# Merge stage of a hybrid decoder step: router products between the halves of a later tile's products, additions that wait for an older tile, a third expert loaded early

## Chip, cores and metric

One core of a Trainium2 chip runs the whole step as one program. The metric is the device time of one execution, in microseconds (us). Times before are the median of three runs; one further execution was profiled.

## What is computed

The step takes 1024 prompt tokens and 64 sample tokens, 1088 rows in all, through one decoder layer: a mixer (not touched here), a layer norm, a mixture of experts and a last block. The rows are cut into nine tiles of 128 (the ninth holds the 64 sample rows). What matters here:

```python
mix, wkv1, ret1 = hybrid_mixer(...)                  # ends with y @ w_out
h = layer_norm(DEEPNORM_ALPHA * x + mix, ln1_g, ln1_b)
ffn = hier_moe(h, router_coarse_w, ...)
# in hier_moe:
cl = (xf @ router_coarse_w + router_coarse_b)        # 4 logits
fl = (xf @ router_fine_w + router_fine_b)            # 16 logits
# the best group of four experts, then the best two experts in it
y = jnp.einsum('nef,efd->nd', h * gate[..., None].astype(h.dtype), expert_w2)
```

## The kernel before, in words

The program is a row of blocks with a barrier between them: projection, mixer, **merge**, **route**, **experts**, finish. Each engine has its own instruction queue and runs it in order; semaphores (`Signal`) tie the queues together. `s.at(t)` is the count of signal `s` when tile `t` is done, `s.at(t, j)` when `j` of its steps are, so `s.at(t, 0)` means that tile `t - 1` is done.

**Merge** works tile by tile, with two buffers of everything (`u = t % 2`). For tile `t`:

- GpSimd (POOL) issues the loads of the mixer's output `yT` and of `x` (`load`), two tiles ahead, behind the power of the tile two before.
- ScalarE (ACT) makes the fp16 high half of `yT`, VectorE (DVE) the low half (`split`, both through the helper of lines 199 and 204).
- TensorE (PE) runs `mix`: two halves of 512 columns, each 8 x 3 products of 128 x 512 in fp16 (L1901), 48 in all. Each half has a PSUM bank of its own.
- VectorE adds `x` to each half (L1977), takes the statistics (L1770) and normalises (L1779 ends it), with a power from GpSimd (L1877) between. That gives `h`.
- ScalarE copies `h` to `h_rows` (L1943) and SyncE (SP) stores it (L1857).
- TensorE transposes `h` in fp32 (`turn`, L1910, 8 transposes into two banks), ScalarE copies the two banks to `hs` (L1949), and TensorE multiplies `hs` by the router's weights (`router`, L1917, 8 fp32 products of 20 columns, which the trace counts as 16).
- VectorE adds the bias and keeps the 20 logits (`logits_of`, L1968).

The order on each engine is written out by hand. On TensorE it is `mix(t + 1)`, `turn(t)`, `router(t)`: the router's products stand right behind the transposes that they need. On VectorE the additions of tile `t` wait for `turn_a.at(t, 0)`, that is for the copies of tile `t - 1`, and `logits_of(t)` stands at the end of tile `t`, ahead of the additions of the next one.

**Route** (VectorE above all) turns the logits into slots and experts. Meanwhile SyncE loads the weights of the first `ExpertWeights.early` experts (3 MB each: `w13` and `w2`, L2198 and L2199) into a ring of four slots. At its end GpSimd gathers the rows of the first four tiles of slots by index (L2194); the block ends when GpSimd is through.

**Experts** begins with the transposes of the first gathered tile (L2302). Its products wait until `ready` has counted their expert (`announce`, L2205). SyncE loads the experts between `early` and 4 once the second gather is in, then expert `e` once expert `e - 4` is done and expert `e - 1` has landed (`done_at`, L2275).

Of the kernel before, what the change touches and what calls it, by code (L numbers as in the profile page):

```python
# [59 lines left out]
NT = SEQ // P  # L60
# [141 lines left out]
def split_lo(dve, lo, x, scale, hi):  # L202

    return dve.scalar_tensor_tensor(lo, x, scale, hi, ALU.mult, ALU.subtract)  # L204
# [1562 lines left out]
def normalize(dve, s, t, base, x, stats, mv, rs, rs_done, out, g, b, eps=LN_EPS):  # L1767

    for half in range(2):
        dve.bn_stats(stats[:, 6 * half:6 * half + 6], x[:, 512 * half:512 * half + 512]).then_inc(s.sem, 1)  # L1770
    dve.wait_ge(s.sem, s.at(t, base + 2))
    dve.memset(mv[:, 3:4], 0.0)
    dve.bn_aggr(mv[:, 0:2], stats[:]).then_inc(s.sem, 1)  # L1773
    dve.wait_ge(s.sem, s.at(t, base + 3))
    dve.tensor_scalar(mv[:, 2:3], mv[:, 1:2], eps, None, ALU.add).then_inc(s.sem, 1)  # L1775
    dve.scalar_tensor_tensor(out, x, mv[:, 0:1], g, ALU.subtract, ALU.mult).then_inc(s.sem, 1)
    dve.wait_ge(s.sem, s.at(t, base + 5))
    dve.wait_ge(rs_done.sem, rs_done.at(t, 1))
    dve.scalar_tensor_tensor(out, out, rs, b, ALU.mult, ALU.add).then_inc(s.sem, 1)  # L1779


def merge(nc, soft, x_rows, shift_p, shift_s, yT_d, wo, wo_in, w_router, vec2, ident_d, ident, halves, h_rows, h_dram, logits, rc, rconst, rc_in):
# [7 lines left out]
    with ExitStack() as ctx:  # L1790
# [9 lines left out]
        def sig(name, per, by=1, primed=False):  # L1800
            return Signal(nc, ctx, "mg_" + name, per, by, primed)
# [21 lines left out]
        turn_a = sig("turn_a", 2, primed=True)  # L1823
# [3 lines left out]
        with nc.Block() as block:  # L1827

            def loop(eng, tile):

                with eng.Fori(0, NT // 2 - 1) as i:
                    for u in range(2):
                        tile(2 * i + u, u, i, True)
                tile(NT - 2, 0, NT // 2 - 1, True)
                tile(NT - 1, 1, NT // 2 - 1, False)
                tile(NT, 0, NT // 2, False)

            def pieces_of(half):
                for c in range(pieces):
                    r, cols = slice(kp * c, kp * c + kp), slice(512 * half, 512 * half + 512)  # L1840
                    yield woh[:, r, cols], wol[:, r, cols], wo[:, r, cols], pieces * half + c

            @block.sync
            def _(sp):
                for dst, src in ((gb, vec2.broadcast_to([P, 2 * D + NG + NE])), (ident, ident_d), (wr, w_router)):
                    sp.dma_start(dst[:], src).then_inc(const_in.sem, 16)


                sp.dma_start(shift_p, x_rows[SEQ:SEQ + 1]).then_inc(stored.sem, 16)
                last = x_rows[SAMPLE0:SAMPLE0 + DB * (DS + 1)].rearrange("(b t) c -> b t c", b=DB)[:, DS]  # L1850
                sp.dma_start(shift_s, last).then_inc(stored.sem, 16)
                sp.dma_start(rc[:], rconst).then_inc(rc_in.sem, 16)


                def store(t, u):
                    sp.wait_ge(rows_a.sem, rows_a.at(t))
                    sp.dma_start(h_dram[t], h_rows[:, t]).then_inc(stored.sem, 16)  # L1857
                with sp.Fori(0, NT) as t:
                    store(t, 0)
                store(NT, 0)  # L1860
                sp.wait_ge(stored.sem, 16 * (TILES + 2))
# [28 lines left out]

            @block.tensor
            def _(pe):
                def mix(t, u, i):
                    pe.wait_ge(y_lo.sem, y_lo.at(t))

                    for half in range(2):
                        for k in range(KD):
                            if isinstance(t, int) and t == 0 and k % kp == 0:
                                pe.wait_ge(wo_lo.sem, pieces * half + k // kp + 1)
                            for n, (x, w) in enumerate(((yh, woh), (yh, wol), (yl, woh))):  # L1900
                                m = nc.tensor.matmul(B[2 * u + half][:], x[u][:, k], w[:, k, 512 * half:512 * half + 512], start=(k == 0 and n == 0), stop=(k == KD - 1 and n == 2))  # L1901
                        m.then_inc(mix_p.sem, 1)

                def turn(t, u):
                    pe.wait_ge(h_d.sem, h_d.at(t))
                    for half in range(2):
                        pe.wait_ge(turn_a.sem, turn_a.at(t, 0))
                        for q in range(4):
                            k = 4 * half + q
                            m = nc.tensor.transpose(B[4 + half][:, q * P:(q + 1) * P], h[u][:, k * P:(k + 1) * P], ident[:])  # L1910
                        m.then_inc(turn_p.sem, 1)

                def router(t, u):
                    pe.wait_ge(turn_a.sem, turn_a.at(t))
                    pe.wait_ge(logit_d.sem, logit_d.at(t, 0))
                    for k in range(KD):
                        m = nc.tensor.matmul(B[6][:, 0:NG + NE], hs[u][:, k], wr[:, k], start=(k == 0), stop=(k == KD - 1))  # L1917
                    m.then_inc(router_p.sem, 1)

                router_p.prime(pe)  # L1920
                mix(0, 0, 0)
                pe.wait_ge(const_in.sem, const_in.at(0))
                with pe.Fori(0, NT // 2) as i:
                    mix(2 * i + 1, 1, i)
                    turn(2 * i, 0)
                    router(2 * i, 0)
                    mix(2 * i + 2, 0, i + 1)
                    turn(2 * i + 1, 1)
                    router(2 * i + 1, 1)
                turn(NT, 0)  # L1930
                router(NT, 0)

# [27 lines left out]
            @block.vector  # L1960
            def _(dve):
                def split(t, u):
                    dve.wait_ge(y_hi.sem, y_hi.at(t))
                    split_lo(nc.vector, yl[u][:], yT[u][:], 1.0, yh[u][:]).then_inc(y_lo.sem, 1)

                def logits_of(t):
                    dve.wait_ge(router_p.sem, router_p.at(t))
                    nc.vector.tensor_tensor(logits[:, t], B[6][:, 0:NG + NE], gb[:, 2 * D:], ALU.add).then_inc(logit_d.sem, 1)  # L1968

                def tile(t, u, i, ahead):  # L1970
                    dve.wait_ge(x_in[u].sem, (i + 1) * 16)

                    dve.wait_ge(turn_a.sem, turn_a.at(t, 0))
                    for half in range(2):
                        c = slice(512 * half, 512 * half + 512)
                        dve.wait_ge(mix_p.sem, mix_p.at(t, half + 1))
                        nc.vector.scalar_tensor_tensor(h[u][:, c], x[u][:, c], ALPHA * W_SCALE, B[2 * u + half][:], ALU.mult, ALU.add).then_inc(h_d.sem, 1)  # L1977
                    dve.wait_ge(h_d.sem, h_d.at(t, 2))
                    normalize(nc.vector, h_d, t, 2, h[u][:], stats, mv, rs[:], rs_g, h[u][:], gb[:, 0:D], gb[:, D:2 * D], LN_EPS * W_SCALE ** 2)
                    if ahead:  # L1980
                        split(t + 2, u)
                    if isinstance(t, int) and t == NT:
                        logits_of(NT - 1)
                    if not (isinstance(t, int) and t == NT - 1):
                        logits_of(t)

                logit_d.prime(dve)
                for half in range(2):
                    for hi, lo, w, c in pieces_of(half):
                        dve.wait_ge(wo_hi.sem, c + 1)  # L1990
                        split_lo(nc.vector, lo, w, W_SCALE, hi).then_inc(wo_lo.sem, 1)
                        if c % pieces == 1:
                            split(half, half)
                dve.wait_ge(const_in.sem, const_in.at(0))
                loop(dve, tile)


# [176 lines left out]
class ExpertWeights:  # L2174


    ahead = 4
    early = 2

    def __init__(self, nc, soft, ctx, arena, ws):  # L2180
        self.ws = ws.rearrange("(e c) p h w -> e p c h w", c=PER_EXPERT)
# [692 lines left out]
```

## Time and profile before

| what | value |
|---|---|
| median of 3 runs | 1526.95 us (1524.91 to 1528.55) |
| profiled execution, its own time | 1532.32 us |
| its span, first to last instruction | 1530.6 us |
| TensorE busy | 85% of the span |
| mean granted TensorE clock | 0.916 |
| merge: start of the first product, of the last addition of logits | 890.38 and 1026.73 us |
| experts: start of the first transposes | 1060.37 us |

The profile was taken on one execution; times within the program are from its span's start. A busy TensorE is not one at its peak, since the ends of its products are modelled and overlap the next ones.

### The profile page before, as it was taken

Reading aid. Unit: us, or ns where it says so; the run is one execution under the profiler, and the core shown is the slowest. Engines: PE = TensorE matmul, PEld = TensorE weight load, DVE = VectorE, ACT = ScalarE, POOL = GpSimd, SP = SyncE. Lnnn points to the kernel's source line nnn. Section 1 sums busy time; section 2 is a strip of 40 time slices with the busy share of each in tenths; the row PEclk is TensorE's granted clock in tenths of the full one; section 3 lists DMA queues with packets and bytes.
Section 4 is the critical chain, followed back from the end, with each engine's and each line's share of the span. In section 5 each row is a group of like instructions: output and inputs, shape, how many; then the busy total and the mean of one; then the engine's idle time right before and its main releaser. Section 6 shows DMA issues by size and latency. Waiting matters only on the chain. (4 is left out here: it accounts for less than half of the span.)

```text
span 1530.6 us, 31577 instructions
## 1 busy us (share of the span) xinstructions
PE 1305.1 (85%) x12172; PEld 815.9 (53%) x12173; DVE 927.6 (61%) x1544; ACT 470.3 (31%) x801; POOL 400.2 (26%) x436
## 2 busy tenths in 40 slices
PE   6999999958888788887987679963998999977987
PEld 3555566627766676676775334541554555533443
DVE  5466644437899698798896654544333433436775
ACT  3232333324443343333430132120232333322232
POOL 0022222213446346256451112201011111003231
PEclk9999999978999989999997589975999999988999
DMA  9899999972434534434400533227889895332531
GB/s 388 293 371 369 373 346 330 314 290 71 157 114 170 172 112 171 172 112 171 164 16 1 199 137 124 85 104 270 331 304 342 334 344 216 131 148 88 167 109 55
DMA packets 89579, 312.54 MB, mean 204 GB/s; under 512 B 8944, under 2 KB 25840, under 8 KB 87032
## 3 DMA queue, kind: packets, MB, share of 16 engines
q1 hardware_dynamic: 46104, 151.70, 26.5%
q0 software_dynamic: 28672, 105.66, 19.7%
q10 hardware_dynamic: 14688, 53.48, 9.6%
q8 instruction: 92, 1.51, 0.4%
q14 instruction: 23, 0.19, 0.0%
HBM read 203.59 MB, written 107.25 MB: 203 GB/s over the span
## 5 line engine op out<-in xcount | busy, mean ns | idle before, releaser
L321 PE MATMUL pj_ps<-pj_wh,pj_xh 128*128 128x448 f16 (+1 forms) x576 | 196.8, 342 | 14.4 <-DVE pj_wl L204 14.4
L321 PE MATMUL pj_ps<-pj_wl,pj_xh 128*128 128x448 f16 (+1 forms) x576 | 196.7, 341 | 0.0
L321 PE MATMUL pj_ps<-pj_wh,pj_xl 128*128 128x448 f16 (+1 forms) x576 | 196.7, 341 | 0.0
L2319 PE MATMUL ex_ps<-ex_w,ex_xh 128*128 x512 | 155.3, 386 | 8.3 <-SPq L2205 5.7
L204 DVE SCALAR_TENSOR_TENSOR pj_xT<-pj_xT 128x1024 f16<-128x1024 f32 x61 | 74.7, 1225 | 77.1 <-ACT pj_xT L199 77.1
L199 ACT ACTIVATE pj_xT<-pj_xT 128x1024 f16<-128x1024 f32 x61 | 64.3, 1055 | 134.2 <-DMA pj_xT<-in_wx 108.7
L1683 POOL TENSOR_TENSOR mx_ET<-mx_L,arena 128x256 f32<-128x256 f32 x80 | 77.0, 982 | 95.7 <-ACT mx_L L1146 85.9
L2319 PE MATMUL ex_ps<-ex_w,ex_xl 128*128 x256 | 98.4, 384 | 0.0
L2425 DVE SCALAR_TENSOR_TENSOR ex_th<-ex_th,ex_ps 128x256 f32<-128x256 f32 x32 | 13.5, 422 | 138.5 <-ACT ex_th L2383 138.5
L878 PE MATMUL mx_ps<-mx_M,mx_ET 64*64 64x64 f32 x1344 | 59.3, 242 | 38.7 <-POOL mx_ET L1683 16.8
L2625 PE MATMUL fi_gate<-h_rows,fi_hh 128*128 128x512 f16 x288 | 88.3, 389 | 1.4 <-DVE fi_hl L204 1.4
L321 PEld LDWEIGHTS pj_ps<-pj_wh,pj_xh 128*128 128x128 f16 x576 | 56.6, 98 | 59.6 <-issue 15.2
L2319 PEld LDWEIGHTS ex_ps<-ex_w,ex_xh 128*128 128x128 f16 x512 | 50.7, 99 | 64.1 <-issue 12.2
L321 PEld LDWEIGHTS pj_ps<-pj_wh,pj_xl 128*128 128x128 f16 x576 | 56.6, 98 | 45.7 <-issue 1.4
L321 PEld LDWEIGHTS pj_ps<-pj_wl,pj_xh 128*128 128x128 f16 x576 | 56.6, 98 | 45.6 <-issue 1.1
L878 PEld LDWEIGHTS mx_ps<-mx_M,mx_ET 64*64 64x64 f32 x1344 | 52.4, 153 | 51.9 <-issue 50.6
L338 POOL DMA_DIRECT2D pj_xT<-in_wx x61 | 32.4, 532 | 176.1 <-DMA ws<-pj_xT 149.2
L2335 PE MATMUL ex_ps<-arena,ex_hidh 128*128 x256 | 76.2, 379 | 1.2 <-DVE ex_hidl L204 1.2
L428 DVE SCALAR_TENSOR_TENSOR arena<-pj_ps,pj_mus 128x448 f32<-128x448 f32 x72 | 41.6, 620 | 57.4 <-PE pj_ps L321 57.4
L895 PE MATMUL mx_ps<-mx_X,mx_MT 64*64 64x64 f32 x1312 | 64.5, 244 | 12.2 <-ACT mx_X L1156 11.6
L1901 PE MATMUL mg_ps<-mg_woh,mg_yh 128*128 128x512 f16 x144 | 55.9, 388 | 15.2 <-DVE mg_yl L204 15.2
L895 PEld LDWEIGHTS mx_ps<-mx_X,mx_MT 64*64 64x64 f32 x1312 | 55.2, 156 | 22.1 <-issue 22.0
(453 smaller groups left out, 2905.5 us busy)
## 6 DMA issues: line engine op xcount, KB each, us to landing
ex_w<-ws SPq DMA_DIRECT2D x16, 2048.0 KB, 10.6
pj_xT<-in_wx POOLq DMA_DIRECT2D x61, 512.0 KB, 6.4
ws<-pj_xT POOLq DMA_DIRECT2D x61, 512.0 KB, 6.9
mx_s0T<-in_wx ACTq DMA_DIRECT2D x35, 512.0 KB, 4.8
ws<-mx_r ACTq DMA_DIRECT2D x35, 512.0 KB, 3.5
arena<-ws SPq DMA_DIRECT2D x16, 1024.0 KB, 15.5
sorted_y<-ex_y ACTq DMA_DIRECT2D x32, 512.0 KB, 6.4
proj<-arena SPq DMA_DIRECT2D x72, 224.0 KB
```

The costliest lines, as they stand in the source:

```text
L199: return act.activation(hi, x, ACT.Copy, scale=scale)
L204: return dve.scalar_tensor_tensor(lo, x, scale, hi, ALU.mult, ALU.subtract)
L321: mm = nc.tensor.matmul(bank[b][:, 0:width], x[:, m, k], packed(y, u, mixed)[:, k], start=(k == 0 and n == 0), stop=(k == KD - 1 and n == 2))
L338: pool.dma_start(raw[c % ring], wx[c]).then_inc(raw_in[c % ring], 16)
L428: nc.vector.scalar_tensor_tensor(stage[b][:, k], bank[b][:, 0:SLICE_M], 1.0 / W_SCALE, mus[:, k, s * SLICE_M:(s + 1) * SLICE_M], ALU.mult, ...
L878: m = mm(B[2 + g][c, h * HALF:(h + 1) * HALF], ET[g][c, h], M[g][c, h], start=True, stop=True)
L895: m = mm(B[4 + g][c, h * HALF:(h + 1) * HALF], MT[g][c, h], X[g][c, h], start=True, stop=True)
L1683: tt(ET[g][:], L[g][:], m, ALU.mult).then_inc(et_g.sem, 1)
L1901: m = nc.tensor.matmul(B[2 * u + half][:], x[u][:, k], w[:, k, 512 * half:512 * half + 512], start=(k == 0 and n == 0), stop=(k == KD - 1 ...
L2319: m = mm(B[u][:], a[u][:, k], w, start=(k == 0 and n == 0), stop=(k == KD - 1 and n == 2))
L2335: m = mm(B[5 + half][:], a[u][:, f], w, start=(f == 0 and n == 0), stop=(f == NF - 1 and n == 2))
L2625: m = nc.tensor.matmul(bank[:], x[:, k], w[:, k, cols], start=(k == 0 and n == 0), stop=(k == blocks - 1 and n == 2))
```

## The change

Three edits. On TensorE `router(t)` moves from behind `turn(t)` into `mix(t + 2)`, between its two halves; `turn(t)` now stands between `mix(t + 1)` and `mix(t + 2)` alone. On VectorE the additions of tile `t` wait for the copies of tile `t - 2` instead of `t - 1`, and `logits_of(t - 1)` moves into tile `t`, behind its `split`. The first two tiles are written out ahead of the loop on ScalarE and VectorE. And `early` becomes 3: one more expert is loaded in the route block, and one less behind the gathers.

```diff
             def loop(eng, tile):
 
-                with eng.Fori(0, NT // 2 - 1) as i:
+                for u in range(2):
+                    tile(u, u, 0, True)
+                with eng.Fori(1, NT // 2 - 1) as i:
...
-                def mix(t, u, i):
+                def mix(t, u, between=None):
                     pe.wait_ge(y_lo.sem, y_lo.at(t))
 
                     for half in range(2):
+                        if half == 1 and between is not None:
+                            between()
...
-                mix(0, 0, 0)
+                mix(0, 0)
                 pe.wait_ge(const_in.sem, const_in.at(0))
-                with pe.Fori(0, NT // 2) as i:
-                    mix(2 * i + 1, 1, i)
-                    turn(2 * i, 0)
-                    router(2 * i, 0)
-                    mix(2 * i + 2, 0, i + 1)
-                    turn(2 * i + 1, 1)
-                    router(2 * i + 1, 1)
+                mix(1, 1)
+                turn(0, 0)
+                with pe.Fori(0, NT // 2 - 1) as i:
+                    for u in range(2):
+                        mix(2 * i + u + 2, u, lambda: router(2 * i + u, u))
+                        turn(2 * i + u + 1, 1 - u)
+                mix(NT, 0, lambda: router(NT - 2, 0))
+                turn(NT - 1, 1)
+                router(NT - 1, 1)
                 turn(NT, 0)
                 router(NT, 0)
...
                     dve.wait_ge(x_in[u].sem, (i + 1) * 16)
-
-                    dve.wait_ge(turn_a.sem, turn_a.at(t, 0))
+                    if not (isinstance(t, int) and t < 2):
+                        dve.wait_ge(turn_a.sem, turn_a.at(t - 1, 0))
...
                     if ahead:
                         split(t + 2, u)
+                    if not (isinstance(t, int) and t == 0):
+                        logits_of(t - 1)
                     if isinstance(t, int) and t == NT:
-                        logits_of(NT - 1)
-                    if not (isinstance(t, int) and t == NT - 1):
-                        logits_of(t)
+                        logits_of(NT)
...
     ahead = 4
-    early = 2
+    early = 3
```

On TensorE in the merge's loop, before, around the end of one mix (`mg_woh` and `mg_wol` are the halves of the output weights, `ident` marks transposes, `mg_wr` the router's weights):

```order
L1901 MATMUL mg_ps<-mg_wol,mg_yh 128x512
L1901 MATMUL mg_ps<-mg_woh,mg_yl 128x512
L1905 ISA
L1907 ISA
L1910 MATMUL mg_ps<-ident,mg_h 128x128 x8
L1914 REGISTER_ALU
L1915 REGISTER_ALU
L1917 MATMUL mg_ps<-mg_wr,mg_hs 128x20 x8
L1894 REGISTER_ALU
L1901 MATMUL mg_ps<-mg_woh,mg_yh 128x512
```

Transposes, router and the next mix stand in one row. The same engine after the change, first in the middle of a mix, then at its end:

```order
L1905 MATMUL mg_ps<-mg_woh,mg_yl 128x512
L1918 ISA
L1919 REGISTER_ALU
L1921 MATMUL mg_ps<-mg_wr,mg_hs 128x20 x8
L1905 MATMUL mg_ps<-mg_woh,mg_yh 128x512
...
L1905 MATMUL mg_ps<-mg_woh,mg_yl 128x512
L1909 ISA
L1911 ISA
L1914 MATMUL mg_ps<-ident,mg_h 128x128 x8
L1896 REGISTER_ALU
L1905 MATMUL mg_ps<-mg_woh,mg_yh 128x512
```

The router's products (now L1921) have 24 products of a mix (now L1905) on either side, and a mix follows the transposes (now L1914) directly.

On SyncE at the route block and behind its end (`ex_w` and `arena` are the two parts of an expert's weights, `done_at` is read before a load that needs an old slot), the difference:

```order
-L2198 DMA ex_w<-ws 128x4x2048
-L2199 DMA arena<-ws 128x2x2048
-L2198 DMA ex_w<-ws 128x4x2048
-L2199 DMA arena<-ws 128x2x2048
-L2040 UNCONDITIONAL_BRANCH
-L2261 UNCONDITIONAL_BRANCH
```

```order
L2204 DMA ex_w<-ws 128x4x2048
L2205 DMA arena<-ws 128x2x2048
L2204 DMA ex_w<-ws 128x4x2048
L2205 DMA arena<-ws 128x2x2048
L2204 DMA ex_w<-ws 128x4x2048
L2205 DMA arena<-ws 128x2x2048
L2046 UNCONDITIONAL_BRANCH
L2267 UNCONDITIONAL_BRANCH
L2204 DMA ex_w<-ws 128x4x2048
L2205 DMA arena<-ws 128x2x2048
L2278 TENSOR_LOAD done_at
```

The first rows are those of before, two pairs ahead of the block's end (the branch); the second those of after, three pairs ahead of it and one behind.

## Rows read from the trace of the kernel before

**Rows 1.** The page, busy time of an engine, share of the span, instructions

```profile
PE 1305.1 (85%) x12172; PEld 815.9 (53%) x12173; DVE 927.6 (61%) x1544; ACT 470.3 (31%) x801; POOL 400.2 (26%) x436
```

**Rows 2.** Windows: us, busy us (count) by engine, clock, DMA share, GB/s

```profile
913.00:927.00 14.00, 13.20 (x74) 7.35 (x73) 5.98 (x12) 3.18 (x4) 2.60 (x3) 1.00 0.27 101
...
941.00:957.00 16.00, 15.20 (x77) 8.09 (x76) 8.04 (x12) 3.42 (x5) 2.59 (x3) 0.89 0.32 118
```

**Rows 3.** Timeline of TensorE: start us, us, engine line op [idle before <-releaser]

```profile
912.98 1.04 PE L1910 MATMUL mg_ps<-ident,mg_h 128*128 128x128 f32 x8
...
940.90 1.04 PE L1910 MATMUL mg_ps<-ident,mg_h 128*128 128x128 f32 x8
942.74 1.96 PE L1917 MATMUL mg_ps<-mg_wr,mg_hs 128*128 128x20 f32 x16 [0.80 <-ACT mg_hs L1949]
944.54 0.38 PE L1901 MATMUL mg_ps<-mg_woh,mg_yh 128*128 128x512 f16 x1
...
945.40 0.62 PE L1901 MATMUL mg_ps<-mg_wol,mg_yh 128*128 128x512 f16 x1
...
948.81 0.39 PE L1901 MATMUL mg_ps<-mg_woh,mg_yh 128*128 128x512 f16 x1
```

**Rows 4.** Waits of TensorE, 903 to 1013 us: us in total, times, longest

```profile
PE mg_ps L1917 <- ACT mg_hs L1949: 5.4, 7, 0.9
```

**Rows 5.** Timeline of TensorE at the end of the merge

```profile
1012.50 1.04 PE L1910 MATMUL mg_ps<-ident,mg_h 128*128 128x128 f32 x8
1014.31 1.96 PE L1917 MATMUL mg_ps<-mg_wr,mg_hs 128*128 128x20 f32 x16 [0.78 <-ACT mg_hs L1949]
1020.45 1.97 PE L1910 MATMUL mg_ps<-ident,mg_h 128*128 128x128 f32 x8 [4.17 <-DVE mg_h L1779]
1023.10 3.60 PE L1917 MATMUL mg_ps<-mg_wr,mg_hs 128*128 128x20 f32 x16 [0.67 <-ACT mg_hs L1949]
```

**Rows 6.** Timeline of VectorE: tiles 0 and 8, tile 2's low half

```profile
902.82 0.69 DVE L1977 SCALAR_TENSOR_TENSOR mg_h<-mg_x,mg_ps 128x512 f32<-128x512 f32 x1 [3.96 <-PE mg_ps L1901]
...
912.09 1.23 DVE L204 SCALAR_TENSOR_TENSOR mg_yl<-mg_yT,mg_yh 128x1024 f16<-128x1024 f32 x1 [3.88 <-ACT mg_yh L199]
...
1014.36 1.28 DVE L1977 SCALAR_TENSOR_TENSOR mg_h<-mg_x,mg_ps 128x512 f32<-128x512 f32 x2 [5.85 <-ACT mg_hs L1949]
1015.67 1.29 DVE L1770 BATCH_NORM_STATS2 mg_stats<-mg_h 128x6 f32<-128x512 f32 x2
...
1019.11 1.28 DVE L1779 SCALAR_TENSOR_TENSOR mg_h<-mg_h,mg_rs,mg_gb 128x1024 f32<-128x1024 f32 x1 [0.52 <-POOL mg_rs L1877]
```

**Rows 7.** Timeline of TensorE in the experts' stage, products right behind transposes

```profile
1079.40 1.04 PE L2302 MATMUL ex_ps<-ident,ex_x 128*128 128x128 f32 x8
1080.27 0.60 PE L2335 MATMUL ex_ps<-arena,ex_hidh 128*128 x2
```

**Rows 8.** Waits of SyncE, 1009 to 1028 us

```profile
SPq L1827 <- PEq L1827: 2.8, 1, 2.8
```

**Rows 9.** Transfers from 1027 to 1046 us

```profile
DMA packets 1600, 6.29 MB, mean 331 GB/s; under 512 B 64, under 2 KB 64, under 8 KB 1600
```

**Rows 10.** Windows between merge and experts

```profile
1030.00:1036.00 6.00, 1.30 (x4) 0.98 (x4) 3.87 (x20) 0.21 (x1) 0.00 (x0) 0.50 1.02 413
...
1045.00:1051.00 6.00, 0.84 (x18) 0.64 (x18) 5.34 (x16) 0.00 (x0) 1.07 (x1) 0.50 0.00 0
...
1054.00:1057.00 3.00, 0.00 (x0) 0.00 (x0) 0.00 (x0) 0.00 (x0) 0.69 (x1) 0.50 0.88 257
```

**Rows 11.** Timeline of GpSimd and TensorE: first gather, first transposes of the experts

```profile
1049.86 1.07 POOL L2194 DMA_INDIRECT ex_x<-h_dram,token_u  x1 [30.86 <-DVEq L2163]
...
1060.37 1.94 PE L2302 MATMUL ex_ps<-ident,ex_x 128*128 128x128 f32 x8 [13.11 <-PEq L2040]
```

**Rows 12.** Timeline of TensorE at its one wait for weights

```profile
1177.53 1.03 PE L2319 MATMUL ex_ps<-ex_w,ex_xh 128*128 x2 [5.67 <-SPq L2205]
```

**Rows 13.** Waits of SyncE, 1094 to 1112 us

```profile
SPq L2275 <- PE ex_ps L2335: 1.9, 1, 1.9
```

## The prediction

> **What bounds the kernel now.** I read the page first. TensorE is busy 85% of the span [rows 1], so what counts is where it stands still or runs slowly, and the change touches two places: the merge stage (890 to 1027 us) and the start of the experts' weight loads (1027 to 1060 us).
>
> The windows by tile come next. In a normal tile of the merge TensorE works 13.2 of 14.0 us at full clock, and VectorE only 6.0 [rows 2]. TensorE is therefore the bound there and the rest is fed in time. The timeline of TensorE shows the missing 0.8 us [rows 3]: at 940.90 the transposes of tile 2 begin, they last 1.04 us, and the router products begin only at 942.74, 0.80 us after the transposes end. The waits of TensorE give the reason and the count: seven waits of the router products (L1917) for the copies of ScalarE (L1949), 5.4 us together [rows 4]. No other wait of TensorE between the first and the last mix is of that size.
>
> The same stretch of the timeline shows one fall of the clock. Some 0.9 us after the router of tile 2 gave way to the next mix (944.54), the products run at 1.2 GHz from 945.40 to 948.81: eight products in 3.41 us, where four took 0.86 us before (944.54 to 945.40) [rows 3]; that window's granted clock is 0.89 [rows 2]. It costs 3.41 - 8 x 0.215 = 1.7 us.
>
> At the end of the stage TensorE is no longer the bound. Its last transposes before the end start at 1012.50, then it stands for 4.17 us until VectorE has normalised tile 8, and does the last transposes and router products at half clock (1.97 and 3.60 us) [rows 5]. VectorE begins the two additions of tile 8 at 1014.36, after an idle time that ended with the copy of tile 7's transposes, not with a product [rows 6].
>
> **The change part by part.**
>
> *Router products between the halves.* The number of instructions stays as it is. Per tile TensorE has 48 products at 0.216 us (10.4 us), 1.80 us of router products (942.74 to 944.54) and the transposes. After transposes that nothing has to wait for, the next products start 0.87 us later, not 1.04 (1079.40 to 1080.27 in the experts' stage) [rows 7]. So each of the seven waits gives back its idle time and the last 0.17 us of the transposes: 5.4 + 7 x 0.17 = **6.6 us**. Tile 7's router keeps its gap, and tile 8's is not touched. What hides the copies in their new place is half a mix: they take 1.1 us, and the router comes 5.2 us of products after the transposes.
>
> What is late next would be the feed. Mix of tile 2 now starts right behind the transposes of tile 0, at 912.98 + 0.87 = 913.85 [rows 3]; its low half is ready at 912.09 + 1.23 = 913.32 [rows 6]: 0.5 us to spare. From the second addition to that point tile 0 took 10.5 us (902.82 to 913.32). For tile 1 VectorE begins after 913.32 and must do both additions, so its feed is done at about 913.4 + 0.65 + 10.5 = 924.6, and mix 3 starts at 913.85 + 10.4 + 1.8 + 0.87 = 926.9: 2.3 us to spare. After that the additions start when a mix ends and the fed mix starts 0.87 + 10.4 + 1.8 + 0.87 = 13.9 us later: 3.4 us. I cost the feed at nothing; an x tile or a low half that came late would show as a wait of mix, and below 0.5 us a tile it leaves most of the gain. The addition of the logits moves behind the low half; at that point the router it needs has been over for about 3 us, so VectorE does not stand, and it takes 0.18 us.
>
> *Additions without the wait for the last transposes.* In the loop this only moves VectorE, which has time. At the end it counts. The last product before 1012.50 began 0.22 us earlier and lasts 0.38 us: mix 8 ends at 1012.66. In tile 0, where nothing held it, the second addition is one instruction of 0.69 us, right at the end of its mix [rows 6]. So tile 8's second addition can start at 1012.70, with the first done in the middle of the mix. From the statistics to the normalised tile it takes 1015.67 to 1020.39, 4.72 us [rows 6]. New end: 1012.70 + 0.72 + 4.72 = 1018.14 instead of 1020.39: **2.2 us**. The transposes and the router of tile 7 (1012.50 to about 1016.2) are still out of the way before that. The store of the last tile isn't next in line: SyncE had its landing and then waited 2.8 us more for the other engines [rows 8].
>
> *The clock.* In the tile of the fall, transposes, idle time and router products stood in one piece of 3.6 us (940.90 to 944.54). Afterwards the longest piece without 512-column products is 1.8 us. I expect no fall in the loop. The profiled run would then give back 1.7 us; whether the timed runs had the fall is not to be seen, so I count half, **0.9 us** (ends 0 and 1.7). For the last transposes I count no gain: they come after 5.6 us of little work instead of 8, and I take half clock as in rows 5.
>
> *A third expert loaded early.* The first two experts are 6.29 MB [rows 9]. They arrive at 413 GB/s, and from 1045 the DMA engines are idle until the gathers [rows 10]. One more expert is half of that, 3.15 MB, at that rate 7.6 us: it ends by 1052.6. The first gather is issued at 1049.86 and its issue takes 1.07 us [rows 11], so some 1.6 us of load lie on top of gathers that keep the DMA engines 88% busy [rows 10]; the next stage starts at 1060.37, when the gathers are in [rows 11]. Bounds: 0 and 1.6 us. The gathers have little slack on the engines, so I take **1.0 us of loss**. The Trainium skill ("DMA: Bandwidth & Descriptors", "Queues, rings and completion order") says that a DMA engine goes round its queues packet by packet; by that the gathers share with the load and are not behind it, and the sum stays as it is.
>
> The gain of it I put at nothing. TensorE waits for weights once, 5.7 us, up to 1177.5 [rows 12]. They come at the end of a chain of loads in which each starts when the one before has landed, and the chain hangs on a wait of 1.9 us, before the load of expert 5, for the products of expert 1 [rows 13]. Experts 2 to 4 may come earlier, expert 5 does not, because it needs expert 1's slot, and so neither does what follows.
>
> **Sum.** Against the profiled execution (1532.32 us): -6.6 - 2.2 - 1.7 + 1.0 = -9.5, 1522.8 us. That execution was 5.4 us above the median of the runs, for a reason that it doesn't show, so for the median I take the clock at half: 1526.95 - 6.6 - 2.2 - 0.9 + 1.0 = **1518.2 us**. I take 0.2% (3.1 us) as about what can be told from no change.
>
> **Rivals.**
>
> - *The stall moves to the feed of the mix.* Every tile then waits for its low half or for VectorE's place in line about as long as it waited for the copies, and only the end gains: 1526.95 - 2.2 - 0.9 + 1.0 = 1524.8 us. For it: 0.5 us to spare at tile 2. Against: 2 to 3 us later, and VectorE at 6 of 14 us [rows 2]. Decides if the feed takes over 13 us instead of 10.5.
> - *The gathers stand behind the whole third load*, 7.6 us late instead of 1.0: 1518.2 + 6.6 = 1524.8 us. Against: most of that load is over before the first gather is issued.
> - *The wait for weights goes*, since the chain of loads runs ahead: 1518.2 - 5.7 = 1512.5 us. Against: the 1.9 us wait before expert 5.
> - *Slower: the clock.* TensorE now turns from large to small products twice a tile. If each of the 14 turns cost a fall like the one at 945.40, that is 14 x 1.7 = 23.8 us: 1526.95 - 6.6 - 2.2 + 1.0 + 23.8 = 1543 us; from five falls on the gain is gone. Against: seven tiles with a turn of twice the length show one fall. The Trainium skill ("TensorE: Matmul & The Clock Gate", "A second HAM failure mode: psum-queue depth-cycling") tells of a clock that oscillates when TensorE pauses often between groups of products; by that rule it would go this way, though the pauses are what the change removes here.
>
> **How the numbers follow.** My forecast 76%, with its own range 1515.5 to 1521 (clock 0 to 1.7, third load 0 to 1.6, and the runs' spread of some 2 us). The expert wait gone 9%; feed 5%; gathers 5%; clock 5%. The range reaches down into the third rival and up to the edge of the first two: 1513 to 1522. Faster by over 0.2%: 76 + 9 = 85%; within 0.2%: the feed and the gathers, 10%; slower: the clock, 5%.
>
> **What would show it.** Right: no wait of the router for L1949's copies but for tiles 7 and 8; transposes 13.0 us apart instead of 14.0; granted clock 1.00 from 904 us to the end of mix 8; tile 8's additions apart, the second 0.04 us behind its mix; the merge some 10 us shorter in the profile; the stretch from the end of the merge to the first transposes of the experts 0 to 1.6 us longer; the 5.7 us wait still there. Wrong: waits of L1901's successor for the low halves, half clock after routers, or a stage of the gathers that grows by more than 2 us.

## The result, and the profile after

The changed kernel took 1511.2 us (median of 4 runs, 1507.92 to 1518.72) against 1527.75 us for the kernel before on the same chip (4 runs, 1524.91 to 1531.51): a ratio of 0.990, with a 95% interval of 0.9873 to 0.9927. It is faster, as forecast, by more than forecast: 1511.2 us lies below the range (1513 to 1522). Later comparisons gave 0.9921 [0.9902, 0.994] and 0.993 [0.9908, 0.9952]. The 17 runs of these have a median of 1514.4 us, all 21 runs of the changed kernel 1513.7 us, against 1525.5 us for 53 further runs of the kernel before. What has to be explained is thus 11 to 12 us, and apart from it why the first runs showed 16.6.

The profiled execution took 1513.71 us, with a span of 1512.0 us and a mean granted clock of 0.916. The page's busy times, which answer to [rows 1], hardly move:

```profile
PE 1302.4 (86%) x12172; PEld 818.2 (54%) x12173; DVE 926.8 (61%) x1544; ACT 470.3 (31%) x801; POOL 400.5 (26%) x436
```

TensorE works 2.7 us less, with as many instructions; what went is idle time above all. The timeline of TensorE after the change, for [rows 3] and [rows 5]; first the beginning of the loop, then the end of the merge (rows of single mix products left out):

```profile
911.71 1.04 PE L1914 MATMUL mg_ps<-ident,mg_h 128*128 128x128 f32 x8
912.58 0.38 PE L1905 MATMUL mg_ps<-mg_woh,mg_yh 128*128 128x512 f16 x1
...
917.76 1.86 PE L1921 MATMUL mg_ps<-mg_wr,mg_hs 128*128 128x20 f32 x16
919.46 0.38 PE L1905 MATMUL mg_ps<-mg_woh,mg_yh 128*128 128x512 f16 x1
...
924.64 1.04 PE L1914 MATMUL mg_ps<-ident,mg_h 128*128 128x128 f32 x8
925.51 0.38 PE L1905 MATMUL mg_ps<-mg_woh,mg_yh 128*128 128x512 f16 x1
...
1002.24 1.04 PE L1914 MATMUL mg_ps<-ident,mg_h 128*128 128x128 f32 x8
1004.06 2.25 PE L1921 MATMUL mg_ps<-mg_wr,mg_hs 128*128 128x20 f32 x16 [0.78 <-ACT mg_hs L1955]
1007.93 1.97 PE L1914 MATMUL mg_ps<-ident,mg_h 128*128 128x128 f32 x8 [1.62 <-DVE mg_h L1779]
1010.58 3.60 PE L1921 MATMUL mg_ps<-mg_wr,mg_hs 128*128 128x20 f32 x16 [0.68 <-ACT mg_hs L1955]
```

No row inside the loop carries a wait any more: the transposes give way to the next mix after 0.87 us, the router's products begin where the products before them end, and tiles follow each other every 12.93 us (911.71 to 924.64) instead of 14.0. The windows of the same execution, the program ahead of the merge, one tile, all seven, the end of the merge, and the stretch in which the clock fell before [rows 2] (us, busy us by engine, clock, DMA share, GB/s):

```profile
0.00:880.00 880.00, 754.30 (x9418) 532.41 (x9419) 618.12 (x1013) 304.27 (x516) 297.82 (x333) 0.91 0.59 212
911.70:924.60 12.90, 12.90 (x73) 7.40 (x72) 7.21 (x12) 3.17 (x4) 2.60 (x3) 1.00 0.33 123
911.70:1002.20 90.50, 90.50 (x505) 51.73 (x504) 46.38 (x77) 21.17 (x27) 17.15 (x19) 1.00 0.29 108
1002.20:1014.70 12.50, 8.90 (x49) 7.99 (x47) 5.07 (x10) 3.29 (x5) 1.52 (x1) 0.64 0.10 42
941.00:957.00 16.00, 16.00 (x90) 9.11 (x88) 8.40 (x13) 3.97 (x5) 4.47 (x6) 1.00 0.34 115
```

In the loop TensorE is busy for all of the 90.5 us, at a granted clock of 1.00; the 0.89 of before is gone. (The first row is for the last section.) The timeline of VectorE, for [rows 6], with the low half that the mix at 925.51 needs, the additions of tile 8, its normalisation, and the first operation of the route block:

```profile
921.09 1.23 DVE L204 SCALAR_TENSOR_TENSOR mg_yl<-mg_yT,mg_yh 128x1024 f16<-128x1024 f32 x1 [3.44 <-ACT mg_yh L199]
...
997.37 0.69 DVE L1983 SCALAR_TENSOR_TENSOR mg_h<-mg_x,mg_ps 128x512 f32<-128x512 f32 x1
1002.44 0.69 DVE L1983 SCALAR_TENSOR_TENSOR mg_h<-mg_x,mg_ps 128x512 f32<-128x512 f32 x1 [4.38 <-PE mg_ps L1905]
1003.16 1.29 DVE L1770 BATCH_NORM_STATS2 mg_stats<-mg_h 128x6 f32<-128x512 f32 x2
...
1006.59 1.28 DVE L1779 SCALAR_TENSOR_TENSOR mg_h<-mg_h,mg_rs,mg_gb 128x1024 f32<-128x1024 f32 x1 [0.52 <-POOL mg_rs L1879]
...
1014.71 0.19 DVE L2102 TENSOR_REDUCE rt_cmax<-logits 128x9 f32<-128x36 f32 x1 [0.32 <-PEq L1827]
```

The low half is ready at 922.32, 3.2 us ahead of its mix: the feed has room. Tile 8's second addition starts at 1002.44, 0.2 us after tile 7's transposes began behind mix 8, and the idle time before it now ends with a product of the mix, not with a copy. From the first transposes of the merge to the first operation of the route block (rt_cmax) it took 1027.23 - 912.98 = 114.25 us before (both from the trace of before) and takes 1014.71 - 911.71 = 103.0 us now.

The third expert's load meets the gathers hardly at all. Timelines of GpSimd and TensorE, for [rows 11]:

```profile
1037.35 1.07 POOL L2200 DMA_INDIRECT ex_x<-h_dram,token_u  x1 [30.87 <-DVEq L2169]
1047.68 1.94 PE L2308 MATMUL ex_ps<-ident,ex_x 128*128 128x128 f32 x8 [12.93 <-PEq L2046]
```

The queues of the transfers between 1039 and 1040.2 us (packets, MB, share of 16 engines; q1 is SyncE's loads, q0 the gathers):

```profile
q0 software_dynamic: 48, 0.20, 66.4%
q1 hardware_dynamic: 52, 0.15, 31.6%
```

Before 1039 only q1 moves data, after 1040.2 only q0. And the wait for weights [rows 12] is gone. The waits of TensorE from 880 to 1400 us (us in total, times, longest) name SPq nowhere; their rows in the merge are these:

```profile
PE mg_ps L1905 <- DVE mg_yl L204: 15.4, 1, 15.4
...
PE mg_ps L1914 <- DVE mg_h L1779: 1.6, 1, 1.6
PE mg_ps L1921 <- ACT mg_hs L1955: 1.5, 2, 0.8
```

The first is the merge's first mix, ahead of the loop. Of the seven waits of [rows 4] none is left; the two that the last row counts are those of tiles 7 and 8, which [rows 5] shows before the change.

By stages the two profiled spans differ by 18.6 us: the mixer's end 1.3, the merge 11.2, the route block 0.2, experts 7.0 and the last block -1.1. So two stages count, and the experiments ask which part of each is the change's own.

### The profile page after: what moved, and what is told of

The parts are those of the page before. It is cut to its first block and busy times, and to the rows that moved or that the text cites. A ratio compares the mean times of both kernels' runs of the same rounds, so it can differ in the third digit from the quotient of the medians.

```text
span 1512.0 us, 31539 instructions
## 1 busy us (share of the span) xinstructions
PE 1302.4 (86%) x12172; PEld 818.2 (54%) x12173; DVE 926.8 (61%) x1544; ACT 470.3 (31%) x801; POOL 400.5 (26%) x436
## 5 line engine op out<-in xcount | busy, mean ns | idle before, releaser
L1905 PE MATMUL mg_ps<-mg_woh,mg_yh 128*128 128x512 f16 x144 | 55.3, 384 | 15.4 <-DVE mg_yl L204 15.4
```

## The experiments

All ratios are against runs of the kernel before on the same chip.

**The parts alone.** `merge_only` has the two edits of the merge and two experts early; `third_only` is the kernel before with three.

```diff
 merge_only, against the changed kernel
-    early = 3
+    early = 2
 third_only, against the kernel before
-    early = 2
+    early = 3
```

> The change without its third edit (two experts loaded early, as before). Both theories: from the first transposes of the merge to the first instruction of the route 103.0 us as in the changed kernel, not 114.2. Theory A, the third early expert is what took the 5.7 us wait for weights (and the half clock behind it, 1.7 us) away: the wait at tile 12 is there again, 4 to 7 us, and the time is 1527.75 - 11.2 = 1516.5 us. Theory B, the wait depends on how late the last packets of a load land, which varies from execution to execution, and not on the third expert: no fixed wait, and the time is that of the changed kernel, 1511 us, with the same spread.

> The kernel before with three experts loaded early and nothing else. Theory A: the wait for weights at tile 12 is gone, 1527.75 - 5.7 - 1.7 = 1520.4 us. Theory B: the wait is there as before in some executions and not in others, 1524 to 1528 us. Both: from the route's first instruction to the experts' first transposes 33.0 to 34.7 us, as before or up to 1.6 us more.

`merge_only` took 1514.5 us (6 runs), ratio 0.9926 [0.990, 0.9953]; `third_only` 1527.55 us (12 runs), ratio 1.0004 [0.9981, 1.0027]. The merge's edits are all of the gain that can be measured; of the third expert neither gain nor loss can, and its interval reaches some 4 us to either side. In the waits of TensorE both still have a short one for weights, first `merge_only`:

```profile
PE ex_ps L2325 <- SPq L2211: 0.8, 1, 0.8
```

and `third_only`:

```profile
PE ex_ps L2319 <- SPq L2205: 1.1, 1, 1.1
```

So the 5.7 us of [rows 12] are down to about 1 us with the third expert alone and without it alike. The place differs: the wait of `merge_only` stands 113 us behind the first transposes of the experts, about where that of [rows 12] stands (117 us), the one of `third_only` 219 us behind them.

**The chain of loads.** In `unchained2` (two experts early) and `unchained3` (three), SyncE issues the load of expert e before it waits for the landing of expert e - 1:

```diff
-                for e in range(weights.early, AHEAD):
+                for e in range(weights.early, AHEAD - 1):
                     weights.announce(sp, e)
...
                     weights.load(sp, e)
-                    weights.announce(sp, e)
+                    weights.announce(sp, e - 1)
+                weights.announce(sp, NE - 1)
```

> The changed kernel with two experts loaded early, and SyncE issues the load of expert e as soon as expert e - 4 is done, ahead of waiting for the landing of expert e - 1. If the wait at tile 12 comes from the chain in which each load starts after the landing of the one before: no wait for weights although only two experts are early, 1511 us or some us less. If it comes from what the DMA engines can carry: the wait stays at 4 to 7 us, 1516 us.

> The changed kernel (three experts early), with the load of expert e issued as soon as expert e - 4 is done, ahead of waiting for the landing of expert e - 1. If the wait for weights comes from the chain of loads whose last packets land now earlier, now later: no wait in the profile, and the mean wait of the profiles so far with the chain (0 to 2.6 us, about 1 us) is saved: 1513 us, not to be told from the changed kernel by its interval. If freer loads only take the DMA engines from the gathers: a wait elsewhere, 1514 us or more.

1515.23 us (6 runs), ratio 0.9928 [0.9905, 0.9951], and 1511.85 us (6 runs), ratio 0.9925 [0.9901, 0.9949]. Neither profile has a wait for weights: expert 8 landed 105.5 and 106.8 us after the experts' stage began, where TensorE needs it at about 111.5. But no gain over the chained versions can be measured: 0.9928 beside 0.9926, 0.9925 beside 0.993.

**Four experts early.** `fourth` is the changed kernel with `early = 4`.

```diff
-    early = 3
+    early = 4
```

> The changed kernel with four experts loaded early: 3.15 MB more, which at 413 GB/s end at about 45 + 2 x 7.6 = 60 us where the gathers begin at 51 and end at 59.6. If the load shares the DMA engines with the gathers (the term of the prediction, sized too large for the third expert): the experts' first transposes come 4 to 8 us later after the route's start (33.0 to 37 to 41 us), and the time is 1515 to 1519 us. If the gathers are limited by their own issue: 33 to 34 us, and 1511 us.

1518.46 us (10 runs), ratio 0.9967 [0.9946, 0.9988]: 4 us of the gain are lost by the median beside `merge_only` on the same chip, 6 us by the ratios. The waits of TensorE show where:

```profile
PE ex_ps L2308 <- PEq L2046: 18.7, 1, 18.7
```

and the queues between 1036 and 1048 us, while the gathers run:

```profile
DMA packets 1243, 4.70 MB, mean 392 GB/s; under 512 B 96, under 2 KB 96, under 8 KB 1243
...
q1 hardware_dynamic: 667, 2.60, 54.3%
q0 software_dynamic: 576, 2.10, 44.0%
```

The first transposes wait 18.7 us instead of 12.9, since load and gathers now move 2.60 and 2.10 MB in the same stretch, at 392 GB/s together. The gathers share with the load and are not behind it, which agrees with the rule of the Trainium skill cited ahead ("DMA: Bandwidth & Descriptors", "Queues, rings and completion order"). So an overlap of load and gathers does cost; with three experts there is almost none.

**The same kernels again.** `after_again`, `after_third` and `before_again` are unaltered copies, for the scatter of the stages.

> The changed kernel once more, unaltered. Theory B (the wait for weights comes and goes, the third expert gives nothing): the change is worth what the merge alone is, 1525.6 - 11.3 = 1514 us, ratio about 0.9926, and the wait at tile 12 lies between 0 and some us. Theory C (the third expert gives something only together with the new merge): ratio 0.990 or lower, 1511 us, again no wait. Both: 103 us from the first transposes of the merge to the route, no half clock in it.

> The changed kernel a third time, on the chip of the run beside it. Theory B as settled by the profiles so far: 103.0 us from the first transposes to the route, 33.0 to 33.2 us from there to the experts, a wait for weights between 0 and 3 us, ratio 0.992.

> The kernel before once more, unaltered, for its profile. Theory A (two early experts make the wait): a wait for weights of 5 to 6 us at tile 12. Theory B (the landing of the last packets varies): anything between 0 and 6 us. Both: 112.5 us from the first transposes of the merge to the route plus 1.7 us for each fall of the clock in between.

`after_again` took 1514.4 us (5 runs), ratio 0.9921 [0.9902, 0.994]; `after_third` 1513.99 us (12 runs), ratio 0.993 [0.9908, 0.9952]; `before_again` 1520.93 us (one run). Stages of the profiles, with the time at half clock inside the merge's loop and the wait for weights (us). The merge counts from its first transposes to rt_cmax, the route from there to the first transposes of the experts, the experts from there to the first product of the last block:

| kernel | first mix at | merge | route | experts | half clock | wait for weights |
|---|---|---|---|---|---|---|
| before | 890.4 | 114.25 | 33.14 | 307.07 | 3.4 | 5.7 |
| before_again | 887.9 | 114.25 | 33.50 | 299.90 | 3.4 | 0.4 |
| third_only | 894.5 | 114.25 | 33.09 | 301.23 | 3.4 | 1.1 |
| changed | 889.1 | 103.01 | 32.96 | 300.04 | none | none |
| after_again | 890.4 | 103.01 | 33.08 | 301.04 | none | 0.5 |
| after_third | 891.8 | 103.01 | 33.23 | 299.17 | none | none |
| merge_only | 886.9 | 102.41 | 33.10 | 301.47 | none | 0.8 |
| unchained2 | 887.5 | 102.42 | 33.20 | 300.22 | none | none |
| unchained3 | 886.0 | 102.42 | 33.24 | 300.09 | none | none |
| old_wait | 892.1 | 105.26 | 33.10 | 299.19 | none | none |
| behind | 886.6 | 104.61 | 33.13 | 301.89 | none | 2.6 |
| fourth | 885.0 | 102.41 | 38.73 | 301.31 | none | 1.9 |

Three things follow. The merge is exact to 0.01 us wherever its code is the same and the clock falls at the same point; 102.41 and 103.01 differ in that the last transposes lie wholly at half clock (1.97 us) or only in part (1.20 us in `unchained3`). The experts' stage of the profile of before was an outlier of 7 us: the unaltered kernel did it in 299.90 us the second time, and the other kernels in 299.17 to 301.89. And the merge starts anywhere from 885.0 to 894.5 us, with code ahead of it that no kernel alters.

The fall of the clock in the old loop came each time. The timeline of `before_again`:

```profile
938.39 1.04 PE L1910 MATMUL mg_ps<-ident,mg_h 128*128 128x128 f32 x8
940.23 1.96 PE L1917 MATMUL mg_ps<-mg_wr,mg_hs 128*128 128x20 f32 x16 [0.80 <-ACT mg_hs L1949]
942.03 0.38 PE L1901 MATMUL mg_ps<-mg_woh,mg_yh 128*128 128x512 f16 x1
...
942.91 0.63 PE L1901 MATMUL mg_ps<-mg_wol,mg_yh 128*128 128x512 f16 x1
```

0.9 us after the router of one tile, the products go from 0.38 to 0.63 us, as at 945.40 in [rows 3]; in `third_only` it is at 978.1, behind a later tile's router. Three profiles of the old loop have one fall each, the nine with the router moved have none. The fourteen turns from large to small products in the new loop cost no fall, with no pause in them, so the slower rival is out. The rule of the Trainium skill that was named with it ("TensorE: Matmul & The Clock Gate", "A second HAM failure mode: psum-queue depth-cycling") speaks of frequent pauses, and without pauses the new loop doesn't test it. The old loop, with a pause of 0.7 to 0.9 us in each of seven tiles, fell once in each of three profiles and didn't oscillate.

**The additions' old wait.** `old_wait` is the changed kernel with the additions of tile t behind the copies of tile t - 1 again.

```diff
-                    if not (isinstance(t, int) and t < 2):
-                        dve.wait_ge(turn_a.sem, turn_a.at(t - 1, 0))
+                    dve.wait_ge(turn_a.sem, turn_a.at(t, 0))
```

> The changed kernel with the additions again waiting for the copies of the tile before (the router's products stay between the halves). By the sum of the prediction only the end pays: the first addition of tile 8 starts behind the copies of tile 7, and from the first transposes to the route it is 102.4 to 103.0 plus 2.2 = 104.7 to 105.2 us; the time is 2.2 us above the changed kernel's. Rival: the wait costs in every tile, since the additions of a tile then start behind the transposes that follow its mix (about 1.9 us later) and the feed of the mix two tiles on has only some 3 us to spare: 1 us a tile or more, 108 us or more.

1514.03 us (6 runs), ratio 0.9921 [0.9903, 0.994], beside 0.9921 for `after_again` on the same chip: the runs don't show the 2.2 us, whose size is below the interval. The profile does. The timeline of VectorE:

```profile
1007.13 1.29 DVE L1982 SCALAR_TENSOR_TENSOR mg_h<-mg_x,mg_ps 128x512 f32<-128x512 f32 x2 [6.67 <-ACT mg_hs L1955]
...
1020.00 0.19 DVE L2101 TENSOR_REDUCE rt_cmax<-logits 128x9 f32<-128x36 f32 x1 [0.32 <-PEq L1827]
```

Both additions of tile 8 wait for a copy again, and the merge is 105.26 us long, 2.25 more than in the changed kernel. In the loop nothing changed.

**Router behind the next tile's transposes.** In `behind` the products of router(t) follow turn(t + 1), and a mix stays whole; what is kept is the distance to the copies.

```diff
-                        mix(2 * i + u + 2, u, lambda: router(2 * i + u, u))
+                        mix(2 * i + u + 2, u)
                         turn(2 * i + u + 1, 1 - u)
-                mix(NT, 0, lambda: router(NT - 2, 0))
+                        router(2 * i + u, u)
+                mix(NT, 0)
                 turn(NT - 1, 1)
+                router(NT - 2, 0)
                 router(NT - 1, 1)
```

> The changed kernel with the router's products of a tile behind the next tile's transposes instead of between the halves of a mix: no copies to wait for there either, but transposes and router stand in one piece of 2.6 us again, without the idle 0.8 us (3.6 us before the change, 1.7 and 0.9 us after it). If the idle time was the whole loss, transposes are 12.9 us apart as in the changed kernel, and the clock holds. If the clock falls because of the length of the piece without large products: one or two stretches of half clock between the first transposes and the end of the last mix, 1.7 us each. Both: the end of the merge some 2 to 3 us longer, since the logits of tile 6, and with them the additions of tile 8, then come behind the last mix.

1517.44 us (5 runs), ratio 0.9941 [0.9916, 0.9966]; not to be told from `after_again` by the intervals. The timeline of TensorE, two tiles of the loop, then the last ones:

```profile
920.19 1.04 PE L1914 MATMUL mg_ps<-ident,mg_h 128*128 128x128 f32 x8
921.06 1.86 PE L1921 MATMUL mg_ps<-mg_wr,mg_hs 128*128 128x20 f32 x16
...
933.12 1.04 PE L1914 MATMUL mg_ps<-ident,mg_h 128*128 128x128 f32 x8
934.00 1.86 PE L1921 MATMUL mg_ps<-mg_wr,mg_hs 128*128 128x20 f32 x16
...
997.80 1.04 PE L1914 MATMUL mg_ps<-ident,mg_h 128*128 128x128 f32 x8
...
1001.70 2.84 PE L1921 MATMUL mg_ps<-mg_wr,mg_hs 128*128 128x20 f32 x16 [1.16 <-ACT mg_hs L1957]
```

A tile takes 12.93 us here too, with no fall, although transposes and router stand in one piece of 2.6 us. What gives the loop its gain is that the router no longer stands right behind its own transposes; that it stands between two halves is worth nothing there. Over the whole merge it is worth 1.6 us (104.61 against 103.01). At the end `behind` loses 3.3 us: from tile 7's transposes to rt_cmax it takes 15.76 us (997.80 to 1013.56) instead of 12.47. The timeline of VectorE shows the reason:

```profile
1000.57 0.18 DVE L1976 TENSOR_TENSOR logits<-mg_ps,mg_gb 128x20 f32<-128x20 f32 x1 [6.77 <-PE mg_ps L1921]
```

The logits of tile 6 wait for a router that now comes behind the last mix, and both additions of tile 8 stand behind them. At the beginning 1.7 us come back, since no router stands between the transposes of tiles 0 and 1 (11.24 us apart, 908.95 to 920.19).

## Where the prediction was right, and which of its terms failed

**The gaps: right, and 0.7 us short.** All seven waits went, and the transposes give way after 0.87 us. The seven tiles took 99.52 us (912.98 to 1012.50, [rows 3, 5]) and take 90.53 (911.71 to 1002.24): 8.99 us less. Gaps and the fall of the clock explain 6.6 + 1.7 = 8.3. The rest is in the router's products, which I took over as 1.80 us long from [rows 3]: they now last 917.76 to 919.46, 1.70 us, 0.1 a tile (the group is 1.86 us instead of 1.96). It is the same in `behind`. In both, other products or transposes stand right ahead of the router with no idle time. The timeline of weight loads (PEld) shows the difference, first before, then after:

```profile
942.74 1.86 PEld L1917 LDWEIGHTS mg_ps<-mg_wr,mg_hs 128*128 128x128 f32 x16 [1.03 <-issue]
917.54 1.97 PEld L1921 LDWEIGHTS mg_ps<-mg_wr,mg_hs 128*128 128x128 f32 x16
```

Before, the group's first load of weights began with its products (942.74); now it begins at 917.54, 0.22 us ahead of them (917.76).

**The feed: right.** Costed at nothing, with 0.5 us to spare at tile 2; it had 0.9 (low half ready at 911.69, mix at 912.58) and then 3.2. The feed rival is out.

**The additions: right.** 2.2 us forecast; the end of the merge, from tile 7's transposes to rt_cmax, went from 14.73 us (1012.50 to 1027.23) to 12.47 (1002.24 to 1014.71), 2.26 less, and undoing that edit alone costs 2.25.

**The clock: the term was half of what it should be.** I put 0.9 us, since whether the timed runs had the fall was not to be seen. All three profiles of the old loop have it and none of the nine with the router moved, so as far as profiles show the whole 1.7 us belonged in the sum. Why it comes at tile 2 or tile 4 and only once stays open.

**The third expert: the term of 1.0 us was wrong.** Nothing is lost (route 32.96 us against 33.14 and 33.50). The step that failed laid 1.6 us of load over the gathers from the end of the first gather's issue. But the gathers' packets start only 24.4 to 24.7 us after the block's start, 0.7 to 1.0 us after that issue ends, and the load ends at 24.9 to 25.2, where I had it at 25.4 (1052.6 - 1027.23): the overlap is some 0.3 to 0.5 us, and the queues above show it. `fourth` shows the price that the mechanism has once there is a real overlap, 5.6 us. The rival in which the gathers stand behind the whole third load is out. That the third expert brings no gain was right, and so was the reason: the load of expert 5 was issued 49.3 us after the experts' start before and 49.9 after.

**The wait for weights: the base was not typical.** The rival in which it goes seemed to come true in the first profile. `before_again` and `third_only` refute that as the change's doing: with the old merge the wait of [rows 12] was gone too, and one of 0.4 and 1.1 us stood some 100 us later. It depends on when the loads land: that of expert 5 took 20.0 us in the profile of before, 18.4 in `before_again` and 16.8 to 17.3 in the others, and as each load waits for the one before, the last one passes it on. What makes one execution's loads land late stays open. I had said that the profile of before doesn't show why it lay 5.4 us above the median; the wait of [rows 12], which two further profiles of the old merge don't have, is as large.

**The sum: the step that failed is its sizes, not its mechanism.** With the measured terms the change is worth 11.2 us (11.8 in the four profiles whose merge took 102.4 us) and nothing for the third expert: 1526.95 - 11.2 = 1515.7 us by the median I started from, 1514.3 by that of the 53 later runs, and the 17 later runs of the changed kernel gave 1514.4. So the forecast of -8.7 us was 2.5 us small, by the clock (0.9 counted, 1.7 measured), the third expert (1.0 of loss counted, none measured) and the router's products (taken over at 1.80 us, measured 1.70, 0.7 in seven tiles).

**The range: the term of the spread was too small.** The corrected sum alone would have stayed inside the range; 1511.2 us lies 7.0 below the forecast, 2.5 by the terms above, 1.4 since the starting median was that much above the 53 later runs, and 3.1 by which four runs came out. I gave the runs some 2 us. The first four runs of the changed kernel were 1507.92 and 1508.68 us at mean granted clocks of 0.926 and 0.927, and 1513.71 and 1518.72 at 0.916 and 0.918. The 17 later ones lie between 1508.75 and 1524.68 us, four of them below 1511.2. So of the first 16.6 us some 5 are the luck of which runs were taken: the four of before lay 2.2 us above the 53 later ones, the four of the changed kernel 3.2 below its 17. No experiment showed a further mechanism in that distance.

## What to carry to other kernels

When one engine is the bound, put between a producer on it and the consumer of another engine's copy whatever work is ready: here half a mix and a whole one in between both brought 12.93 us a tile, and which it was mattered only at the end. Price a fall of the clock in full if the code pattern that comes before it in every profile goes, and take the base from more than one profile, since one wait of 5.7 us in a single execution can pose as the change's gain. For a load placed ahead of gathers, compare its end with the first gathered packet, not with the gather's issue: here three experts, which overlap by 0.3 to 0.5 us, cost nothing that could be measured, and four cost 5.6 us.

## What the hardware showed that was not expected

- The time goes with the granted clock, with the same code. Over 53 runs of the kernel before a least-squares line gives 6.7 us less for each 0.01 of mean granted clock (correlation -0.69), over the 17 later runs of the changed one 6.4 us (-0.76). The first 880 us, ahead of anything that was changed, in the windows of `fourth`, to be read beside the first row of the changed kernel's windows:

```profile
0.00:880.00 880.00, 738.45 (x9418) 517.22 (x9419) 621.90 (x1014) 304.85 (x516) 300.20 (x335) 0.93 0.59 213
```

  TensorE has as many products, and is busy for 16 us less at 0.93 than the changed kernel at 0.91; the merge starts at 885.0 instead of 889.1. What sets the clock that an execution is granted stays open.
- A piece of transposes, 0.8 us of idle time and router products, 3.6 us long, cost one fall of the clock in a loop of seven such pieces in three of three profiles, twice at tile 2 and once two tiles later; a piece of 2.6 us without the idle time cost none. Whether the length or the idle time decides is not shown.
- Equal loads of 3 MB from the same place in the program took 16.8 to 20.0 us from issue to landing.
